# The last expert's gather, done fifteen passes early, and an up activation in two halves

## The edit

The gather for the last expert (pass 31) is made in pass 15 (`LAST_AT`), with 64 columns instead of 128, and ScalarE copies its result to a place of its own, `xe_last`. Pass 30 gathers nothing, and the activation behind its up projection is done in two halves, as the last pass had it already. The path for experts with more tokens than their places hold gets a gather of its own. The semaphores `h_sum` and `rms_sum` are one, `norm_sum`.

```diff
@@ -253,6 +253,7 @@
         EC = KT * CAP
         gs, us, sg = (view(regC, i * EC, HALF, 2, CAP) for i in range(3))
         xe = view(regC, 3 * EC, KT, P)
+        xe_last = view(regB, NB * D + D // 2, KT, CAP)
         Ssel, Swt = view(regC, 3 * EC + KT * P, NB + 1, P), view(regA, 0, NB + 1, P)
         y_single, rows_sb = view(regD, 0, D // 2), view(regD, D, 2, D // 2)
         gs_wide, sg_wide, y_rows = view(regC, 0, KT, P), view(regA, (NB + 1) * P, KT, P), view(regD, 0, 2, D // 2)
@@ -423,6 +425,7 @@
         COUNT_BANK, SUMS_BANK, WT_BANK = 7, 1, 6
         FILL = 3.4028235e38
         SELECTED = (2, 1)
+        LAST_AT = WIDE + 1
         PW_LATE = WIDE + 2
         PW_EARLY, PW_RANKED = 1, IN_GAP
         SCATTER = ((0, 4), (5, 6), (7, 2), (1, 0))
@@ -1080,11 +1083,19 @@
                     pe.wait_ge(main.selected, j + 2)
                     pe.wait_ge(main.added, added + 5)
                     turn_selection(main)
+                    if q == LAST_AT:
+                        gather(slice(0, CAP))[1].then_inc(last_gathered, 1)
                     pe.wait_ge(main.mid_ready, j + 1)
                     pe.wait_ge(main.added, added + 2)
                     weights_step(main, DOWN_ROWS, down, chunks(4, 6))
+                elif q == E - 2:
+                    turn_rows(main, 2 * j + 2, 1, UP_TURNED)
+                    pe.sem_inc(main.gathered, 1)
+                    for half in range(2):
+                        pe.wait_ge(main.mid_ready, j + 1 + half)
+                        weights_step(main, DOWN_ROWS, down, chunks(4 + half, 5 + half))
                 else:
-                    pe.wait_ge(main.selected, j + 1)
+                    pe.wait_ge(main.selected, j + (2 if q == LAST_AT + 1 else 1))
                     gather(blocks=range(HALF // 2))
                     turn_rows(main, 2 * j + 2, 1, UP_TURNED)
                     gather(blocks=range(HALF // 2, HALF))[1].then_inc(main.gathered, 1)
@@ -1093,9 +1104,8 @@
 
             def last_pass(chunks):
 
-                j, half, added = E - 1, pair_of(E - 1)[1], returns(E - 1)
-                own = slice(half * CAP, (half + 1) * CAP)
-                tokens = lambda k: xe[:, k, own]
+                j, added = E - 1, returns(E - 1)
+                tokens = lambda k: xe_last[:, k, :]
 
                 def back(n):
                     if n > 0:
@@ -1132,9 +1142,9 @@
                 halves_step(UP_ROWS, tokens, 3)
                 back(3)
                 turn_rows(main, 2 * j + 2, 1, UP_TURNED)
-                pe.wait_ge(main.mid_ready, j + 1)
+                pe.wait_ge(main.mid_ready, j + 2)
                 halves_step(DOWN_ROWS, down, 4)
-                pe.wait_ge(main.mid_ready, j + 2)
+                pe.wait_ge(main.mid_ready, j + 3)
                 halves_step(DOWN_ROWS, down, 5)
                 pe.wait_ge(main.added, added + KT)
 
@@ -1210,6 +1220,7 @@
             pe.br_lt(n_extra, 1, on_true="after_extra", on_false="extra_passes").branch_hint(skip_extra)
             with nc.body("extra_passes", valid_engines=[mybir.EngineType.PE]):
                 pe.wait_ge(main.selected, E + 2)
+                gather(EXTRA_PLACE)
                 turn_selection(main)
                 pe.wait_ge(main.xe_ready, E + 2)
                 with pe.Fori(0, n_extra) as i:
@@ -1645,6 +1656,12 @@
                                               rankv[:, b, bass.ds(e + i, 1)], None, ALU.is_equal)
                 return ins
 
+            def select_last():
+
+                for b in range(NB + 1):
+                    ins = v.tensor_scalar(Ssel[:, b, 0:CAP], iota_c[:, 0:CAP], rankv[:, b, E - 1:E], None, ALU.is_equal)
+                return ins
+
             def select_tokens_wide():
                 for i in range(2):
                     for b in range(NB + 1):
@@ -1708,7 +1725,7 @@
                 vlink(v.tensor_scalar(us, us, LIMIT, -LIMIT, ALU.min, ALU.max))
                 v.scalar_tensor_tensor(gs, us, 1.0, sg, ALU.add, ALU.mult).then_inc(ps.mid_ready, 1)
 
-            def last_up_step(item, col):
+            def up_halves_step(item, col):
 
                 dve.wait_ge(main.turned, 2 * item + 2)
                 for i in range(2):
@@ -1805,7 +1822,7 @@
             def main_pass(q, i=0, turn=UNROLL):
                 nonlocal vlink
                 j = i * turn + q
-                vlink = chained(dve, main.vector_step, base=j * STEPS)
+                vlink = chained(dve, main.vector_step, base=j * STEPS + (2 if q == E - 1 else 0))
                 if q == WIDE:
                     wide_pass()
                 else:
@@ -1814,11 +1831,13 @@
                         dve.wait_ge(main.gathered, j + 2)
                         if q == WIDE + 1:
                             select_weights(q)
-                        if q + 2 == WIDE:
+                        if q == LAST_AT:
+                            ins = select_last()
+                        elif q + 2 == WIDE:
                             ins = select_tokens_wide()
-                        elif q < E - 1:
+                        elif q + 2 < E - 1:
                             ins = select_pair(j + 2)
-                        if q < E - 1:
+                        if q + 2 < E - 1:
                             ins.then_inc(main.selected, 1)
                         else:
                             dve.sem_inc(main.selected, 1)
@@ -1836,17 +1855,20 @@
                         add_y(main, 0, (0,), SCATTER_BDOWN)
                     elif first and 0 < q < E - 1:
                         add_y(main, back, (0, 1))
-                    if q < E - 1:
+                    if q < E - 2:
                         up_step(main, j, bass.ds(j, 1))
                     else:
-                        last_up_step(j, bass.ds(j, 1))
+                        up_halves_step(j, bass.ds(j, 1))
                     if q == 1:
                         add_y(main, 0, (1, 2, 3), SCATTER_BDOWN)
                     elif first and q > 0:
                         add_y(main, back, (2, 3) if q < E - 1 else (3,), SCATTER if q < E - 1 else SCATTER_LAST)
                 if q == 0:
                     swap_weights()
-                assert vlink.count[0] == (STEPS if q < E - 1 else STEPS + 2)
+                if q == LAST_AT:
+                    dve.wait_ge(last_gathered, 1)
+                    select_pair(j + 2)
+                assert vlink.count[0] == (STEPS if q < E - 2 else STEPS + 2)
 
             def wide_pass():
 
@@ -1886,7 +1908,7 @@
             n_extra = dve.value_load(ov_table_i[0:1, 2 * MAX_OV:2 * MAX_OV + 1], min_val=0, max_val=MAX_OV)
             with dve.If(n_extra > 0):
                 dve.wait_ge(main.gathered, E + 2)
-                select(main, bass.ds(E, 1), bass.ds(E, 1))
+                select(main, bass.ds(E, 1), bass.ds(E, 1), columns=EXTRA_PLACE)
                 with dve.Fori(0, n_extra) as i:
                     e = dve.value_load(ov_table_i[0:1, bass.ds(i, 1)], min_val=0, max_val=E - 1)
                     after = dve.value_load(ov_table_i[0:1, bass.ds(i + 1, 1)], min_val=0, max_val=E)
@@ -2190,7 +2212,15 @@
                 half = pair_of(q)[1]
                 if q == 0:
                     beside_first_pass()
-                if q < E - 1:
+                if q == LAST_AT:
+                    act.wait_ge(last_gathered, 1)
+                    for i in range(2):
+                        a(xe_last[:, i * HALF:(i + 1) * HALF, :],
+                          bank[GATHER_BANK + i][:, 0:HALF * CAP].rearrange("p (f c) -> p f c", f=HALF), ACT.Copy)
+                if q == E - 2:
+                    act.sem_inc(main.xe_ready, 1)
+                    y_out(half, j)
+                elif q < E - 1:
                     gathered_out(main, j + 1, None if half else 0, (0, 1) if half else ())
                     y_out(half, j)
                 else:
@@ -2236,7 +2266,7 @@
             act.wait_ge(table_ready, 1)
             n_extra = act.value_load(ov_table_i[0:1, 2 * MAX_OV:2 * MAX_OV + 1], min_val=0, max_val=MAX_OV)
             with act.If(n_extra > 0):
-                gathered_out(main, E + 1, 0, ())
+                gathered_out(main, E + 1, 0, (0, 1), EXTRA_PLACE)
                 with act.Fori(0, n_extra) as i:
                     rows_out(extra, i, 2, 0, GATE_ROWS)
                     sigmoid(extra, i)
```

More of the change, by code:

```diff
@@ L345, in hybrid_step @@
         h_squares, h_added, h_sums = sem("h_squares"), sem("h_added"), sem("h_sums")
-        h_sum, h_root, hrs_ready = sem("h_sum"), sem("h_root"), sem("hrs_ready")
+        norm_sum, h_root, hrs_ready = sem("norm_sum"), sem("h_root"), sem("hrs_ready")
+        last_gathered = sem("last_gathered")
         top_ready, top_exp, sel_ready, rank_done = sem("top_ready"), sem("top_exp"), sem("sel_ready"), sem("rank_done")
@@ L352, in hybrid_step @@
         pair_ready, count_done = sem("pair_ready"), sem("count_done")
-        h2_ready, sq_ready, rms_done, rms_sum, rms_root = (
```

(13 more changed lines are left out.)

## The computation

```python
def expert_block(args):
    xblk, eid = args
    g = xblk @ w_gate[eid] + b_gate[eid]
    u = xblk @ w_up[eid] + b_up[eid]
    g = jnp.minimum(g, SWIGLU_LIMIT)
    u = jnp.clip(u, -SWIGLU_LIMIT, SWIGLU_LIMIT)
    hmid = (u + 1.0) * (g * jax.nn.sigmoid(SWIGLU_ALPHA * g))
    return hmid @ w_down[eid] + b_down[eid]
...
h = x + (jax.nn.sigmoid(ga) * o_a + jax.nn.sigmoid(gb) * o_b) @ w_o
h = h + moe(rms_norm(h, norm2_g), ...)       # top-4-of-32, the expert blocks above, weighted and summed
h = h + jax.nn.sigmoid(rms_norm(h, norm3_g) @ w_ple_gate) * (p[i] @ w_ple_proj)
```

## The kernel as it stood

| what | value |
|---|---|
| time, median of 3 runs | 1250.92 us (1250.82 to 1251.45) |
| the profiled execution, its own time | 1249.45 us |
| its span | 1247.7 us |
| TensorE busy | 1205.3 us (97%) |
| VectorE, ScalarE busy | 369.1 us (30%), 235.3 us (19%) |
| granted TensorE clock over the span | 0.999 |
| chain that ended last | PE 80%, DMA 14%, DVE 4% |
| ScalarE's copy of the up rows, L2148, mean of one | 597 ns |
| load of one 2 MB chunk of up weights, issue to landing | 24.7 us |

### Its profile

The page is one execution under the profiler, slowest core; times in us unless marked ns, Lnnn a source line. Parts: engine busy times, 40 slices in busy tenths (PEclk is TensorE's granted clock), DMA queues, the critical chain, the costliest instruction groups (busy, mean ns, idle before and its releaser), DMA issues.

```text
span 1247.7 us, 15591 instructions
## 1 busy us (share of the span) xinstructions
PE 1205.3 (97%) x6082; PEld 652.3 (52%) x6082; DVE 369.1 (30%) x984; ACT 235.3 (19%) x454; POOL 22.2 (2%) x60
## 2 busy tenths in 40 slices
PE   8999999999999999999999999999999999999998
PEld 6887888884434344343334544443434434343456
DVE  3427743235221222212121321212122221212136
ACT  2424431123111111111111111111111111111133
POOL 2001100010000000000000000000000000000000
PEclk9999999999999999999999999999999999999999
DMA  9735658558999999999999999999999999999980
GB/s 302 246 123 179 229 178 327 177 223 330 427 427 428 428 428 429 429 429 429 428 429 429 428 424 427 399 428 427 427 428 429 428 429 429 429 429 428 422 318 35
DMA packets 72938, 455.81 MB, mean 365 GB/s; under 512 B 7350, under 2 KB 42340, under 8 KB 47548
## 3 DMA queue, kind: packets, MB, share of 16 engines
q1 hardware_dynamic: 66464, 443.83, 86.5%
q0 software_dynamic: 2736, 9.08, 2.0%
q10 hardware_dynamic: 3692, 2.28, 0.7%
HBM read 449.33 MB, written 5.83 MB: 365 GB/s over the span
## 4 chain that ended last, share of the span: by engine, by line
PE 80%; DMA 14%; DVE 4%; issue 1%; ACT 1%; DVEq 0%; ACTq 0%; SPq 0%
PE bank L917 41%; PE bank L679 17%; DMA ring<-in_w_up_dram 14%; PE bank L942 5%; PE bank L994 3%; PE bank L1234 2%; PE bank L925 2%; PE bank L1116 2%; PE bank L935 2%; PE bank L962 1%; DVE regC L1691 1%; PE bank L865 1%; PE bank L950 0%; DVE hT L1727 0%; PE bank L721 0%
## 5 line engine op out<-in xcount | busy, mean ns | idle before, releaser
L917 PE MATMUL bank<-ring,regC 128*64 128x512 f32 x2880 | 634.8, 595 | 16.6 <-DMA ring<-in_w_up_dram 14.6
L917 PEld LDWEIGHTS bank<-ring,regC 128*64 128x64 f32 x2880 | 199.8, 137 | 404.9 <-issue 371.0
L1691 DVE TENSOR_TENSOR regC<-bank,biasT 128x512 f32<-128x512 f32 x61 | 42.2, 692 | 578.0 <-PE bank L925 576.6
L679 PE MATMUL bank<-regA,ring 128*128 128x264 f32 x832 | 189.5, 386 | 0.0
L679 PEld LDWEIGHTS bank<-regA,ring 128*128 128x128 f32 x832 | 156.3, 190 | 26.6 <-issue 0.8
L2148 ACT ACTIVATE regD<-bank 128x512 f32<-128x512 f32 x62 | 37.0, 597 | 236.9 <-PE bank L917 228.2
L1727 DVE TENSOR_TENSOR hT<-hT,bank 128x264 f32<-128x264 f32 x144 | 56.7, 426 | 78.3 <-PE bank L962 25.3
L2158 ACT ACTIVATE regD<-bank 64x512 f32<-64x512 f32 x60 | 35.5, 592 | 192.2 <-PE bank L917 191.9
L942 PE MATMUL bank<-regC,regB 128*128 128x128 f32 x544 | 69.2, 281 | 0.0
L942 PEld LDWEIGHTS bank<-regC,regB 128*128 128x128 f32 x544 | 63.1, 191 | 3.9
L962 PE MATMUL bank<-regE,regD 128*128 128x264 f32 x224 | 55.9, 393 | 0.0
(11 more groups left out here) (354 smaller groups left out, 687.0 us busy)
## 6 DMA issues: line engine op xcount, KB each, us to landing
ring<-in_w_up_dram SPq DMA_DIRECT2D x62, 2048.0 KB, 24.7
ring<-in_w_down_dram SPq DMA_DIRECT2D x62, 2048.0 KB, 26.1
ring<-in_w_gate_dram SPq DMA_DIRECT2D x62, 2048.0 KB, 21.7
ring<-in_w_in_dram SPq DMA_DIRECT2D x28, 1024.0 KB, 6.7
out_dram<-ring POOLq DMA_DIRECT2D x9, 512.0 KB, 5.9
ring<-in_state_gla_dram POOLq DMA_DIRECT2D x8, 512.0 KB, 4.9
ring<-in_w_o_dram SPq DMA_DIRECT2D x4, 1024.0 KB, 7.7
ring<-in_w_gate_dram SPq DMA_DIRECT2D x4, 1024.0 KB, 30.6
```

The costliest lines, as they stand in the source:

```text
L679: ins = mm(zbank((kind, f))[:, 0:T], front[s][:, k, half * P:(half + 1) * P], rhs[:, k, :], start=(k == 0), stop=(k == KT - 1))
L917: ins = mm(bank[b][n * CAP:(n + 1) * CAP, :], lhs(k + i), by_k[s][:, i, n * 512:(n + 1) * 512], start=(k + i == 0), stop=(k + i == KT - 1))
L1691: return v.tensor_tensor(out, v_in, bias.to_broadcast([P, HALF, 2, CAP]), ALU.add)
```

## On the chip

New time over old: 1.0022, so close to no change.

| what | before | after |
|---|---|---|
| time, median of 9 runs | 1250.92 us | 1253.92 us (1252.13 to 1254.81) |
| ratio of the times | | 1.0022, 95% interval 1.0013 to 1.0031 |
| the profiled execution, its own time | 1249.45 us | 1253.24 us |
| its span | 1247.7 us | 1251.4 us |
| granted TensorE clock over the span | 0.999 | 0.997 (0.996 or 0.997 in all nine runs) |

The kernel is slower by 3.0 us, 0.22% (0.13% to 0.31%), and its profiled execution is longer by 3.7 us. The two traces place these 3.7 us in three pieces.

What follows compares the result with a forecast made beforehand. In the expert passes TensorE and the stream of expert weights were taken to run level, whichever is behind setting a change's worth. The gather's + 4.4 us less 3.2 us at the end gave + 1.2 us: 1252.1 us, range 1249.3 to 1254.2.

Steps and rivals of the forecast that it cites:

- the likeliest case: Whole kernel: 1252.1 us, + 1.2 us; within 0.2% of before had a chance of 0.78.
- the two mechanisms of the sum: Gather behind the wide pass makes the tail start 4.4 us later; pass 30 without its gather gains 3.2 us.
- counter-case: Behind the wide pass: narrow matmuls take half the time, gather about 2.5 us, prefetch leaves 1 us at the end; 1248.7 us.
- the gap that it had read from 780 to 790 us: Weight stream behind the wide pass: DMA share 0.85 and 0.90, a 2.2 us loss; each us of TensorE delay adds one.
- that term: Half-column gather behind the wide pass: 32 matmuls at 0.105 us plus 16 short ones at 0.06 to 0.08, about 4.4 us.
- The gain at the end: Pass 30: 5.24 us of gather goes, 0.7 us of copy and 1.36 us of activation are uncovered; 3.2 us gained.
- The step that failed: Pass 30: with the activation in halves, its first half costs 1.36 us, as in the last pass.

## Review

### Why the time went up, and where the prediction stood

The forecast was 1252.1 us, + 1.2 us; measured were 1253.92 us, + 3.0 us, inside the range of 1249.3 to 1254.2 us but 1.8 us above the likeliest case. The kernel is slower by 0.22%, an outcome (slower by over 0.2%) that had been given a chance of 0.14. The direction held, and so did the two mechanisms of the sum, a gather that delays the end and a shorter end; one term was missing, and that the time still lies in the range is luck, for no part of the sum or its counter-case stood for that term. In the profiled executions, + 3.7 us, the 2.5 us above the forecast are 0.55 us from the gather, 0.24 us from the end and 1.70 us from the clock.

**Main cause, shown: the gather was moved to a place where TensorE's time is passed on to the end, and costs 4.95 us there, while the end gains 2.96 us.** The prediction said that TensorE is late behind the wide pass, that the loads of the weights wait for slots there, and that the stream, full from there on, cannot win the delay back. It is so. With the gather alone added in pass 15, the stretch from the wide pass to the last up chunk of pass 30 grew by 4.5 us (5.2 us with a full gather, and the time by 5.3 us), the weight stream lost 4.8 to 5 us more between 740 and 800 us, and SyncE's longest wait for a slot grew from 8.6 to 12.5 us. The same gather added in pass 29, where TensorE waits for weights, made 2.2 us and left that wait at 8.6 us. And the changed kernel with its gather in pass 29 took 1250.41 us, 3.5 us less. Only the place of the loss was off: the prediction had all of it in the gap that it had read from 780 to 790 us, and some 3.4 of the 4.8 us opened right behind the gather, from 750 to 760 us.

**The size of that term.** The prediction had 4.4 us, by the pace of other matmuls with 32 and 128 columns. The gather took 4.65 us and came out as 4.95 us in the chain (4.5 and 4.6 us in two other kernels with the same gather). Halving its columns saved 0.1 us: 3.71 / 32 = 0.116 us from one instruction to the next with 64 columns, 0.118 us with 128. The Trainium skill, "TensorE: Matmul & The Clock Gate", section "LDWEIGHTS (loading the stationary operand)", has a weight load take its columns over 1.2 ns, however many rows it has; as an estimate from that figure, 128 columns take 107 ns. The trace agrees for these 32 instructions, with some 10 ns on top, but the gather's 16 short ones, whose stationary operand has 32 rows and the same 128 columns, went at 59 ns, so there the measured pace differs and decides. The counter-case of the prediction, that narrow matmuls run in half the time and the prefetched weights absorb part, to end at 1248.7 us, fell on both counts.

**The gain at the end** was put at 3.2 us: 5.24 us of gather less 0.7 us for ScalarE's copy and 1.36 us for half the activation, both hidden until then. The trace has 2.96 us. Nearly all of the missing 0.24 us is the turn, 0.67 us instead of 0.44 us now that it stands behind a wait. With the changed end alone, and no gather in pass 15 (a kernel that computes other numbers for the last expert), the time was 2.1 us below that of before.

**The step that failed** is the sentence that the first half of the activation costs in pass 30 what it does in the last pass, 1.36 us, with nothing put beside it for TensorE's clock. Two waits, 0.70 and 1.38 us with only a turn between them, left TensorE nearly idle for 2.7 us, and behind them the granted clock was 0.50, which is 1.2 GHz, until about 1175.5 us; the down step took 8.72 us instead of 7.02 us. With the two waits filled by idle transposes it took 7.17 us at full clock. That is the 1.7 us missing from the sum: 4.95 - 2.96 + 1.70 = 3.7 us, the difference of the two spans. In the last pass the wait of 1.4 us alone is followed by 7.11 us at full clock. The Trainium skill, same page, section "Part 1: The HAM clock gate", describes a gate that halves the array's clock behind idling and lifts it by activity; the trace agrees in both levels and in the order of events.

**What stays open.** That the slow down step is the clock is read from the trace. What decides whether the clock falls is not shown. The same end without the gather in pass 15, with the same two waits unfilled, kept the clock (7.14 us) in its profiled run; so that the filling kept it, in one profiled run, is likely and not proved. The mean clock leans the same way: 0.996 or 0.997 in all nine runs of the changed kernel, 0.998 or 0.999 in nine of ten with the waits filled, and in eight of ten with that end alone. But it is a weak witness. The kernel before, which has a full TensorE where the two waits are, shows 0.997 in 9 of the 39 runs made beside the experiments, and in each trace the clock is 0.50 in the last microseconds too, where TensorE has no work left. In the times the term is not separated either: the filled kernel was 1.0 us faster by the medians, with overlapping intervals.

### What to carry to other kernels

Work moved off the end is worth what it costs at its new place: look for a stretch where the engine waits for the stream, with enough waits behind it, and not for one where the stream waits for the engine. The busy share of the engine tells the two apart poorly (29.4 to 30 of 30 us behind the wide pass, 27.3 us from 1130 to 1160 us); a dip in GB/s (397 against 429) marks the one place, and the engine's waits for weights mark the other. Count the waits between the new place and the end, not those of the whole stretch. Before work is taken out, write down which waits it covers, and reckon with a fall of the engine's clock behind them. Do not expect a narrower matmul to be shorter where the weight loads set its pace.

### What the runs showed of the hardware

- In float32 with a 128x128 stationary operand, 64 and 128 moving columns run at the same pace, 0.116 and 0.118 us from one recorded instruction to the next. With 32 rows in the stationary operand, by turns rows 0 to 31 and 32 to 63, it is 0.94 / 16 = 0.059 us with 64 columns and 0.99 / 16 = 0.062 or 1.09 / 16 = 0.068 us with 128.
- The clock fell to half in two profiled runs though no single wait was over 1.4 us; before it fell, the engine had worked 0.67 us in 2.7 us. In a third run the same waits left it at full. Where it fell, it cost 1.5 to 1.7 us over 32 matmul instructions of 512 columns (8.72 and 8.69 us against 7.02 to 7.17 us).
